# The last gate of a two-block model: order of residual sums, weight halves and squares

**Trace summary.** One profiled execution on the slowest core, in us unless ns is written; L12 is line 12 of the kernel. 1 busy time (PEld: TensorE's weight loads), 2 busy tenths in 40 slices (PEclk: granted clock), 3 DMA queues, 4 the chain that ended last, 5 costly groups with the idle time before them and its releaser, 6 DMA issues.

```text
span 934.2 us, 17836 instructions
## 1 busy us (share of the span) xinstructions
PE 912.8 (98%) x7222; PEld 874.7 (94%) x7222; DVE 668.3 (72%) x1171; ACT 479.3 (51%) x851; POOL 57.7 (6%) x125
## 2 busy tenths in 40 slices
PE   8999999999999999999999999999999999999996
PEld 6899998999999999997999989999999999999996
DVE  6654566579878778788789876786757665656667
ACT  5365354646655455466365644554336544444455
POOL 4012100011000000000000000000102000000001
PEclk9999999999999999999999999999999999999998
DMA  7543543545465555554644453555646665666641
GB/s 279 181 137 113 158 119 110 180 147 181 136 202 180 177 187 182 183 180 155 203 138 134 136 179 115 168 188 174 191 139 185 201 184 187 189 186 182 185 128 46
DMA packets 43169, 154.72 MB, mean 166 GB/s; under 512 B 4688, under 2 KB 6224, under 8 KB 42960
## 3 DMA queue, kind: packets, MB, share of 16 engines
q1 hardware_dynamic: 43088, 153.59, 53.2%
HBM read 152.52 MB, written 1.05 MB: 164 GB/s over the span
## 4 chain that ended last, share of the span: by engine, by line
PE 85%; DVE 9%; ACT 3%; issue 2%; DMA 1%; SPq 0%; DVEq 0%; ACTq 0%
PE bank L249 84%; DVE wl L1287 3%; ACT wh L838 1%; DMA raw<-in_wts 1%; DVE work L1659 0%; DVE wh L1283 0%; ACT work L1095 0%; DVE work L1640 0%; DVE hT L1861 0%; DVE tmpb L1576 0%; DVE work L1657 0%; DVE tmpb L1859 0%; DVE a1l L1303 0%; DVE tmpb L1572 0%; DVE tmpb L1854 0%
## 5 line engine op out<-in xcount | busy, mean ns | idle before, releaser
L1287 DVE TENSOR_TENSOR wl<-raw,wh 128x1024 fp32r<-128x1024 f32 x285 | 353.4, 1248 | 130.1 <-ACT wh L838 128.4
L838 ACT ACTIVATE wh<-raw 128x1024 fp32r<-128x1024 f32 x249 | 259.6, 1052 | 147.2 <-PE bank L249 139.1
L249 PE MATMUL bank<-a2h,wh 128*128 128x256 f32 x896 | 255.0, 285 | 0.6 <-DVE wl L1287 0.6
L249 PE MATMUL bank<-a2h,wl 128*128 128x256 f32 x896 | 251.6, 282 | 0.0
L249 PE MATMUL bank<-a2l,wh 128*128 128x256 f32 x896 | 249.5, 281 | 0.0
L249 PE MATMUL bank<-a1h,wh 128*128 128x258 f32 (+1 forms) x800 | 226.2, 285 | 3.2 <-DVE wl L1287 1.7
L249 PE MATMUL bank<-a1h,wl 128*128 128x258 f32 (+1 forms) x800 | 224.4, 282 | 0.0
L249 PE MATMUL bank<-a1l,wh 128*128 128x258 f32 (+1 forms) x800 | 220.1, 282 | 0.7 <-DVE a1l L1303 0.6
L249 PEld LDWEIGHTS bank<-a2h,wh 128*128 128x128 f32 x896 | 168.7, 188 | 3.9 <-issue 2.7
L249 PEld LDWEIGHTS bank<-a2h,wl 128*128 128x128 f32 x896 | 168.7, 188 | 0.0
L249 PEld LDWEIGHTS bank<-a2l,wh 128*128 128x128 f32 x896 | 167.6, 188 | 0.3
(11 more groups left out here) (233 smaller groups left out, 994.1 us busy)
## 6 DMA issues: line engine op xcount, KB each, us to landing
raw<-in_wts SPq DMA_DIRECT2D x285, 512.0 KB, 3.7
csb<-in_cst SPq DMA_DIRECT2D x1, 1428.0 KB, 10.8
hT<-in_xT SPq DMA_DIRECT2D x2, 544.0 KB, 4.5
out<-va SPq DMA_DIRECT2D x2, 512.0 KB, 2.9
va<-in_pT SPq DMA_DIRECT2D x1, 256.0 KB, 3.9
gr<-in_lamv SPq DMA_DIRECT2D x1, 128.0 KB, 10.6
ccol<-in_fcst SPq DMA_DIRECT2D x1, 126.0 KB, 4.8
```

Of the source, the lines that this page charges most:

```text
L249: return e.matmul(o, lhsT, rhs, start=start, stop=stop, skip_group_check=True)
L838: e.activation(wh[:, i % NHL, :], raw[:, i % NRAW, :], ACT.Copy).then_inc(s_hi, 1)
L1287: e.tensor_tensor(lo, src, hi.bitcast(F32), ALU.subtract).then_inc(s_lo, 1)
```

**Timings so far.**

| | us |
|---|---|
| time, median of 3 runs (lowest, highest) | 935.72 (935.69, 936.19) |
| profiled execution: its own time, its span | 935.41, 934.2 |
| TensorE busy (share of the span) | 912.8 (98%) |
| VectorE busy | 668.3 (72%) |
| ScalarE busy | 479.3 (51%) |
| TensorE busy from 897.00 to 904.50 of the span | 6.42 of 7.50 |
| TensorE busy from 904.50 to 914.60 | 9.63 of 10.10 |
| TensorE busy from 914.60 to 924.00 | 9.40 of 9.40 |
| TensorE busy from 924.00 to 934.20 | 3.13 of 10.20 |

**Task.**

```python
def rms_norm_2(x, g):
    xf = x.astype(jnp.float32)
    y = xf * lax.rsqrt(jnp.mean(xf * xf, axis=-1, keepdims=True) + EPS)
    return (y * g.astype(jnp.float32)).astype(x.dtype)

...
        h2 = rms_norm_2(x, g_mlp[i])
        x = x + jnp.square(jax.nn.relu(h2 @ w_ff1[i])) @ w_ff2[i]

        gate_p = jax.nn.sigmoid(rms_norm_2(x, g_ple[i]) @ w_ple_gate[i])
        x = x + gate_p * (p[i] @ w_ple[i])
    return rms_norm_2(x, g_final)
```

**Change tried.** The last block of halves before the residual sums is no longer made ahead of them; the eight residual sums run two tiles ahead of the weighed rests, with no weight half and no pair of squares between them. The squares are added in one tree afterwards, and TensorE sums one tile with ones in gate tile 3 instead of two in gate tile 2. ScalarE makes the high halves of blocks 3 to 6 of the gate before the root, and that of block 7, which VectorE made, after the first sigmoid. `gate_square` and `gate_add` change places with their neighbours from tile 4 on instead of from tile 7 and tile 6. The last tile's square and weighing move from ScalarE to VectorE; GpSimd adds four squares instead of five.

```diff
+def by_vector(i):
+    return i % 8 == 4 and i < B_GP
...
-    return (i + 4) // 8
+    return (min(i, B_GP - 1) + 4) // 8
...
         s_x2, s_ph, s_pl, s_pp, s_rl, s_zq, s_x3 = (sem(f"s_{n}") for n in ("x2", "ph", "pl", "pp", "rl", "zq", "x3"))
-        s_gq, s_gg, s_gm, s_xf, s_y, s_yt = (sem(f"s_{n}") for n in ("gq", "gg", "gm", "xf", "y", "yt"))
+        s_gq, s_gg, s_gm, s_xf, s_y, s_yd, s_sqf, s_yt = (sem(f"s_{n}") for n in ("gq", "gg", "gm", "xf", "y", "yd", "sqf", "yt"))
         s_oa, s_od = sem("s_oa"), sem("s_od")
...
                 e.wait_ge(s_sq, 14 + 3)
-                mm(bank[B_GS][:, 0:S], ones, qk[:, 3, 0:S], True, False)
-                e.wait_ge(s_sq, 14 + 6)
-                mm(bank[B_GS][:, 0:S], ones, qk[:, 7, 0:S], False, True).then_inc(s_sum, 1)
+                mm(bank[B_GS][:, 0:S], ones, qk[:, 0, 0:S], True, True).then_inc(s_sum, 1)
...
             def turn_out(m):
-                e.wait_ge(s_y, m + 1)
+                if m < 7:
+                    e.wait_ge(s_y, m + 1)
+                else:
+                    e.wait_ge(s_yd, 1)
                 for b in range(2):
...
                 tile(B_GP + m, bank[GATE_BANK[m]][:, 0:S], A1[0], A1[1], range(KT),
-                     mid=gate_sum if m == 2 else None).then_inc(s_blk, 1)
+                     mid=gate_sum if m == 3 else None).then_inc(s_blk, 1)
                 if m >= 4:
...
             e.wait_ge(s_rs, 7)
-            e.wait_ge(s_sqp, Q_FIN + 5)
+            e.wait_ge(s_sqp, Q_FIN + 4)
             token_sum(qk[:, 0, 0:S], True, False)
-            e.wait_ge(s_sqa, 52 + 7)
-            token_sum(qk[:, 1 + 6 % 4, 0:S], False, False)
-            turn_out(6)
-            e.wait_ge(s_sqa, 52 + 8)
-            token_sum(qk[:, 1 + 7 % 4, 0:S], False, True).then_inc(s_sum, 1)
+            for m in (5, 6, 7):
+                if m == 6:
+                    turn_out(6)
+                if m < 7:
+                    e.wait_ge(s_sqa, 52 + m + 1)
+                else:
+                    e.wait_ge(s_sqf, 1)
+                t = token_sum(qk[:, 1 + m % 4, 0:S], False, m == 7)
+            t.then_inc(s_sum, 1)
             turn_out(7)
...
                 for i in range(made["n"], min(n, N_BLOCKS)):
-                    if i % 8 != 4:
+                    if not by_vector(i):
                         e.wait_ge(s_raw[i % NRAW], 16 * (i // NRAW + 1))
...
                 e.activation(qk[:, m, 0:S], xk(m), ACT.Square).then_inc(s_sqa, 1)
-                if m == 5:
-                    hi_to(B_GP + 4)
+            hi_to(B_GP + 7)
             root(6, bank[B_GS][:, 0:S], S, 1024)
...
                 x = tmpb[:, m % 6, 0:S]
-                hi_to(B_GP + m + 5)
-                if m == 7:
+                if m >= 4:
                     gate_square(m - 1)
...
                 e.activation(x, x, ACT.Sigmoid).then_inc(s_gg, 1)
-                if m == 7:
-                    e.preload_act_table_set(EXP_SET)
-                elif m:
+                if m == 0:
+                    hi_to(B_GP + 8)
+                elif m < 4:
                     gate_square(m - 1)
-            gate_square(7)
+            e.preload_act_table_set(EXP_SET)
             e.wait_ge(s_sum, 8)
...
                     hi, lo, src = wh[:, i % NHL, :], wl[:, i % NHL, :], raw[:, i % NRAW, :]
-                    if i % 8 == 4:
+                    if by_vector(i):
                         e.wait_ge(s_raw[i % NRAW], 16 * (i // NRAW + 1))
...
                     z_lo(FF1 + j, (j - 1) % 4, tmpb[:, (j - 1) % 6, 0:S])
-                if j >= LAG2:
+                if LAG2 <= j < FF2 + LAG2 - 1:
                     lo_to(down2(j - LAG2) + 4)
-            pairs = {"n": 14}
-            def square_pair(a, b, squares):
-                e.wait_ge(s_sqa, squares)
-                e.wait_ge(s_sq, pairs["n"])
-                e.tensor_tensor(qk[:, a, 0:S], qk[:, a, 0:S], qk[:, b, 0:S], ALU.add).then_inc(s_sq, 1)
-                pairs["n"] += 1
-            for m in range(9):
-                if m < 8:
-                    if m < 6:
-                        e.wait_ge(s_down, 3 + m // 2 + 1)
-                    else:
-                        e.wait_ge(s_blk, B_GP)
-                    e.tensor_tensor(xk(m), xk(m), FD(m), ALU.add).then_inc(s_x3, 1)
-                if m:
-                    weighed_lo(N_GATE, m - 1, a1l[:, m - 1, 0:S], a1h[:, m - 1, 0:S], xk(m - 1), COL_GPLE)
-                if m in (3, 5, 7):
-                    square_pair(m - 2, m - 3, 44 + m - 1)
-                if m == 5:
-                    square_pair(3, 1, 44 + 4)
+            def block_out(m):
+                if m < 6:
+                    e.wait_ge(s_down, 3 + m // 2 + 1)
+                else:
+                    e.wait_ge(s_blk, B_GP)
+                e.tensor_tensor(xk(m), xk(m), FD(m), ALU.add).then_inc(s_x3, 1)
+            block_out(0)
+            block_out(1)
+            for m in range(8):
+                if m < 6:
+                    block_out(m + 2)
+                weighed_lo(N_GATE, m, a1l[:, m, 0:S], a1h[:, m, 0:S], xk(m), COL_GPLE)
             lo_to(B_GP + 4)
-            square_pair(7, 6, 44 + 8)
-            square_pair(7, 5, 44 + 8)
+            e.wait_ge(s_sqa, 44 + 8)
+            square_tree(0, 8, S, 14)
+            lo_to(B_GP + 6)
...
             for m in range(8):
-                if m >= 6:
+                if m >= 4:
                     gate_add(m - 1)
                 gate_root(m)
-                if 1 <= m < 6:
+                if 1 <= m < 4:
                     gate_add(m - 1)
-                lo_to(B_GP + m + 5)
+                if m in (0, 2):
+                    lo_to(B_GP + (7 if m == 0 else 8))
             gate_add(7)
+            e.wait_ge(s_xf, 8)
+            e.wait_ge(s_sqp, Q_FIN + 3)
+            e.tensor_tensor(qk[:, 4, 0:S], xk(7), xk(7), ALU.mult).then_inc(s_sqf, 1)
+            e.tensor_scalar(gr[:, 7, :], xk(7), ccol[:, COL_GFIN + 7:COL_GFIN + 8], None, ALU.mult).then_inc(s_yd, 1)
             e.wait_ge(s_rs, 8)
...
             square_add(Q_UP2, 2, lambda m: 3 + m % 4, 5, S, 36)
-            square_add(Q_FIN, 0, lambda m: 1 + m % 4, 5, S, 52)
+            square_add(Q_FIN, 0, lambda m: 1 + m % 4, 4, S, 52)
...
```

**Outcome.** About level: a run takes 0.41% less time than it did.

The changed kernel takes 932.26 us (median of 5 runs, 931.56 to 932.55) against 935.74 us (935.69 to 936.19): ratio 0.9959, 95% interval 0.9949 to 0.9970, so 3.5 us faster. The profiled execution took 932.55 us, its span is 931.1 us. The granted clock is 0.999, and TensorE is again busy 98% of the span.

A forecast was written before the change was run, and what follows sets the result against it. The prediction took a chain changing hands between VectorE, ScalarE and TensorE as the bound at the kernel's end, with TensorE 98% busy overall. Gains of 2.0, 0.2 and 2.2 us, 4.4 together, gave 931.3 us, range 930.0 to 933.0.

The forecast's parts named there:

- The entry: Entry to the gate: without a 1.23 us weight subtraction, residual adds start sooner and two gate tiles run unbroken; 2.0 us gained.
- The six tiles after it: Gate tiles after the first two: a 0.47 us wait goes, transposes hold TensorE about 0.7 us; net 0.2 us gained.
- The end: From the last gate tile to the last logarithm: 5.2 us falls to about 3.0 us, 2.2 us gained.
- The way to end slower: Weight block 6, fetched later, lands late, holds ScalarE from the root and so TensorE from tile 5: about 937 us.

**Why the total was near and the account of it was not.**

**The main cause.** Weight work left the chain of VectorE and ScalarE that follows the norm's root: two subtractions of about 1.2 us were made ahead of the root, and a cast of 0.69 us went from VectorE to ScalarE. Moving these weight halves alone, with nothing else changed, took the kernel from 935.97 to 933.10 us, and the chain from the root's own logarithm to the last logarithm from 22.01 to 19.65 us. The new entry (residual sums two tiles ahead of the weighed rests, the low half of gate block 2 after them, the squares in one tree) adds to that, but only once the halves have moved. The parts were added one after the other, and measured by the stretch from the high half of gate block 2 to the last logarithm: the halves bring 2.36 us (the cast 0.99 of it), the entry on top of them, with the high half of block 6 ahead of the root, 1.77, the last square on VectorE 0.35, and the new order of squares and gate sums loses 0.65; together 3.83 (34.89 to 31.06). In the measured time it is 3.5 us, 935.74 to 932.26.

**The time.** 931.3 us was forecast, in a range of 930.0 to 933.0, with 4.4 us as the gain; 932.26 was measured. Cut at the start of gate tile 2 and the end of tile 7 on TensorE, the stretch became 2.03, 0.41 and 1.39 us shorter, where 2.0, 0.2 and 2.2 were forecast: two sizes were near, and the end was taken 0.8 us too large. So the total lies in the range, 1 us above its centre. But these three numbers are not what the three parts of the change bring, as the runs with single parts show: here the sum was near although two of its parts were put down to the wrong cause.

**The entry, forecast at 2.0 us straight to the end.** The size was right for TensorE: tile 2 starts 2.03 us sooner. The step that failed is that this lies on the path by itself. With the entry alone the kernel took 936.49 against 935.97 us: TensorE ran ahead and then waited 3.31 us for a low half that VectorE made behind the root, the root came 0.46 us later, and the chain behind it kept its 22.01 us. With the halves moved and the old entry, TensorE was the limit from 902.74 to 923.34 of that trace, and only then did the entry bring 1.77 us.

**The six tiles after it, forecast as near zero.** They became 0.41 us shorter for TensorE, where 0.2 was forecast. One wait of 0.47 us for a low half was seen to go, and one for the transposes was expected in exchange; it is 0.43 us, where 0.7 was expected. What the moved halves were to save on VectorE has no term of its own in the forecast: this one has TensorE's wait, and the next says only that the last product no longer waits behind weight work. By moving the halves alone the six tiles became 0.66 us shorter and the stretch behind them 1.70: 2.36 us in the trace, 2.87 in the time.

**The end, forecast at 2.2 us, 5.2 us from the last tile to the last logarithm falling to 3.0.** It fell to 3.8 (922.00 to 925.80), and this is the term that was mis-sized most. In the kernel before, the last product with the root started at 925.27, 1.5 us behind the tile that it reads, as VectorE was late by weight work. The halves alone remove this: with them the same product waits 0.68 us for TensorE, and from the last tile to the last logarithm it is 3.49 us. The tail's own changes, the new order of squares and gate sums and the last tile's square on VectorE, to which the forecast also gave a gain, bring nothing together: with both undone the kernel took 931.51 us, with the order alone undone 931.36, against 932.26 (stretches of 30.76, 30.41 and 31.06 us). The forecast of 3.0 us took TensorE's last tile as the start of the tail, and here it is not: with eight of its matmuls left out TensorE was through 0.97 us sooner and the stretch was the same, 31.06 us. The new order puts the square of a tile in front of the next sigmoid, and the gate sum in front of the next product with the root; so sum, square, weighing, sigmoid and product follow one another in a closed round of 2.08 us. In the old order, up to tile 6, the sigmoid of a tile does not wait for the square of the one before: with the order alone put back VectorE was ready 1.20 us ahead of the last tile, and from the last product with the root to the last logarithm it took 924.85 - 921.90 = 2.95 us, near the 3.0 of the forecast.

**The way to end slower.** The forecast feared that the load of weight block 6 would come later, hold ScalarE and with it the root. The load did come later and did hold ScalarE 1.44 us, but ScalarE was done 0.40 us before TensorE's sum for the root. It cost nothing.

What stays open: how the 1.37 us beside the cast divide between the subtractions of blocks 4 and 5 and the other places of halves was not tried. The high half of block 6 was behind the root in the run with the halves alone, so the 1.77 us hold it together with the entry. The steps of the sum come from one trace each and in one order; in another order they would share differently, as the entry shows.

**What to carry to other kernels.**

An engine that is busy 98% of the span need not set the end of it: where a late value (here the norm's root) opens a chain on other engines, price the work inside that chain first, and move what does not need the value ahead of it. A gain at the entry counts only as far as the next engine can use it, so test the parts alone and together; here the earlier entry gave nothing alone and 1.77 us once weight halves had left the chain behind the root. A loop between two engines should let the next tile's function start before the last tile's result is finished; here the square of a tile in front of the next sigmoid, and the sum in front of the next product, cost 0.65 us.

**What the runs showed of the hardware.**

With the entry alone changed, TensorE waited 3.31 us ahead of gate tile 4, and then its granted clock fell. The table by windows of that kernel gives, for each window, its length, TensorE, its weight loads, VectorE, ScalarE and GpSimd busy (with counts), the granted clock, and the DMA's busy share and GB/s:

```profile
907.00:912.00 5.00, 1.83 (x14) 1.57 (x12) 1.66 (x3) 4.49 (x6) 0.00 (x0) 1.00 0.02 9
912.00:914.00 2.00, 1.86 (x14) 1.90 (x15) 1.97 (x4) 1.27 (x4) 0.00 (x0) 0.88 0.00 0
914.00:915.00 1.00, 1.00 (x7) 1.00 (x7) 0.97 (x4) 1.00 (x2) 0.00 (x0) 0.50 0.00 0
915.00:916.20 1.20, 1.20 (x7) 1.20 (x7) 1.20 (x2) 1.01 (x3) 0.29 (x1) 0.50 0.06 14
```

At 0.50, the 1.2 GHz level, matmuls came 0.21 us apart instead of 0.12, and the fall came while TensorE was already running again: tile 4 took 4.12 us (912.13 to 916.25) where it takes 2.91 before (911.63 to 914.54). It did not reach the end, as the chain behind the root was the limit, but little of TensorE's lead was left: it was through with tile 7 at 925.77, and the last product with the root started at 925.97.

A gate sum on VectorE takes about twice as long when it starts while GpSimd adds squares. VectorE and then GpSimd in the kernel with only the weight halves moved:

```profile
916.18 0.42 DVE L1869 TENSOR_TENSOR hT<-hT,tmpb 128x256 f32<-128x256 f32 x1
...
917.31 0.84 DVE L1869 TENSOR_TENSOR hT<-hT,tmpb 128x256 f32<-128x256 f32 x1
```

```profile
917.13 0.74 POOL L1932 TENSOR_TENSOR qk<-qk 128x256 f32<-128x256 f32 x1 [1.27 <-ACT qk L1255]
```

The Trainium skill, page "SBUF — State Buffer", section "Who interferes with whom", says that an instruction of VectorE with two inputs in SBUF contends with one of GpSimd that reads SBUF; the trace agrees, 0.84 us for the sum that starts at 917.31, during GpSimd's addition, and 0.42 us for the one at 916.18, when GpSimd does not run.
